# Mixture-of-experts tiles: rows gathered for three tiles at once, features on the partitions, in place of a gather and a turn for each tile

### What does this kernel compute?

```python
def moe_ffn(h, router_w, router_b, w_gate, w_up, w_down, s_gate, s_up, s_down):   # h (256, 1024) float32
    ...
    # 64 experts, each token takes 8 of them; row_tok lists the tokens of each expert, row_w their weights
    def expert_block(args):
        rows, e = args
        xb = h[rows]
        return (jax.nn.silu(xb @ w_gate[e]) * (xb @ w_up[e])) @ w_down[e]

    yb = lax.map(expert_block, (row_tok.reshape(n_blocks, MOE_BLOCK), block_e))
    routed = jnp.zeros((T, d), jnp.float32).at[row_tok].add(yb.reshape(P, d).astype(jnp.float32) * row_w[:, None])
    ...
```

### Which lines change?

The gather is done once for three tiles (nine times a layer). The token rows are now stationary (128 tokens x 128 features) and the one-hot columns of three tiles (384) move, so the result has the features on the partitions and no turn follows. Each of the eight feature blocks takes four products into one of two PSUM banks in turn; ScalarE copies the even blocks and VectorE the odd ones (128x384 each) to `XT`, which now fills the three rows of `bc`. VectorE writes a tile's one-hot three tiles ahead. The copies of gathered rows to `X` and the eight transposes of each tile are gone. The broadcast row that lay in `bc` has a buffer of its own.

```diff
--- before.py
+++ after.py
@@ -46,6 +46,7 @@
 RING = 6
 BIG = 1e30
 GU_PAIR = 8192
+BATCH = 3
 DN_PAIR = 4096
 
 
@@ -824,7 +825,9 @@
     m.hr = sb("hr", [P, 2, TT, D], F32R)
     m.gux = sb("gux", [P, GU_PAIR // 2])
     m.ys = sb("ys", [P, 2, D], F32R)
-    m.sr = sb("sr", [P, TT, P], F32R)
+    m.sr3 = sb("sr", [P, TT, BATCH * P], F32R)
+    m.sr = m.sr3[:, :, 0:P]
+    m.grow = sb("grow", [P, D])
     m.sb = sb("sb", [P, TT, P], BF16)
     m.st = sb("st", [P, T], F32R)
     m.rk = sb("rk", [P, TT, NB])
@@ -1149,12 +1152,11 @@
     L = str(layer)
     sem = lambda n: c.sem(n + L)
     s_ready, sb_ready = sem("s_ready"), sem("sb_ready")
-    x_ps, x_sb, xt_ps, xt_act, xt_dve = (sem(n) for n in ("x_ps", "x_sb", "ext_ps", "ext_act", "ext_dve"))
+    xt_ps, xt_act, xt_dve = (sem(n) for n in ("ext_ps", "ext_act", "ext_dve"))
     gu_ps, silu_done, slot_ps, wsl_ready, st_sb, act_ready = (sem(n) for n in ("gu_ps", "silu_done", "slot_ps", "wsl_ready", "st_sb", "act_ready"))
     at_ps, at_sb, y_ps, y_hi, y_lo, scat = (sem(n) for n in ("at_ps", "at_sb", "ey_ps", "y_hi", "y_lo", "scat"))
     ident = c.cst[:, C_ID:C_ID + P]
-    X = m.bc[:, 1, :]
-    XT = m.bc[:, 2, :].rearrange("p (k s) -> p k s", k=KD)
+    XT = m.bc[:].rearrange("p n d -> p (n d)").rearrange("p (k s) -> p k s", k=KD)
     scaled = m.actT[:, :, 0:P]
     plan = groups()
     last = len(plan) - 1
@@ -1165,7 +1167,7 @@
         @block.sync
         def _(sp):
 
-            sp.dma_start(m.bc[:, 0, :], bc_row(a, (3, 9)[layer])).then_inc(m.bc_landed, 16)
+            sp.dma_start(m.grow[:], bc_row(a, (3, 9)[layer])).then_inc(m.bc_landed, 16)
             for g, (col, n) in enumerate(plan):
                 if g < 2:
                     continue
@@ -1182,23 +1184,17 @@
 
         @block.tensor
         def _(pe):
-            def gather(g):
-
-                pe.wait_ge(s_ready, g + 1)
-                for h in range(2):
+            def gather(b):
+
+                pe.wait_ge(s_ready, BATCH * (b + 1))
+                for k in range(KD):
+                    if k >= 2:
+                        pe.wait_ge(xt_dve if k % 2 else xt_act, 4 * b + k // 2)
                     for part in range(2):
                         for t in range(TT):
-                            mm = pe.matmul(pt[:, 1 + h, :], m.sr[:, t, :], m.hr[:, part, t, 512 * h:512 * (h + 1)],
+                            mm = pe.matmul(pt[:, 1 + k % 2, 0:BATCH * P], m.hr[:, part, t, P * k:P * (k + 1)], m.sr3[:, t, :],
                                            start=part + t == 0, stop=part + t == 2)
-                    mm.then_inc(x_ps, 1)
-
-            def turn(g):
-
-                pe.wait_ge(x_sb, 2 * g + 2)
-                for k in range(KD):
-                    mm = pe.transpose(pt[:, 1 + k // 4, P * (k % 4):P * (k % 4 + 1)], X[:, P * k:P * (k + 1)], ident)
-                    if k % 4 == 3:
-                        mm.then_inc(xt_ps, 1)
+                    mm.then_inc(xt_ps, 1)
 
             def scatter(g):
 
@@ -1211,17 +1207,17 @@
                 mm.then_inc(scat, 1)
 
             gather(0)
-            turn(0)
             for g, (col, n) in enumerate(plan):
+                b, at0 = g // BATCH, P * (g % BATCH)
                 rows = [slice(P // n * i, P // n * (i + 1)) for i in range(n)]
                 own = range(before[g], before[g] + n)
-                pe.wait_ge(xt_act, g + 1)
-                pe.wait_ge(xt_dve, g + 1)
+                pe.wait_ge(xt_act, 4 * b + 4)
+                pe.wait_ge(xt_dve, 4 * b + 4)
                 for k in range(KD):
                     for i, at in enumerate(own):
                         if k == 0:
                             pe.wait_ge(m.gu_landed[at % GU_SLOTS], 16 * (at // GU_SLOTS) + 16)
-                        mm = pe.matmul(pt[rows[i], 0, :], XT[:, k, rows[i]], m.gu[at % GU_SLOTS][:, 512 * k:512 * (k + 1)],
+                        mm = pe.matmul(pt[rows[i], 0, :], XT[:, k, at0 + rows[i].start:at0 + rows[i].stop], m.gu[at % GU_SLOTS][:, 512 * k:512 * (k + 1)],
                                        start=k == 0, stop=k == KD - 1)
                 mm.then_inc(gu_ps, 1)
                 if g > 0:
@@ -1234,21 +1230,20 @@
                 for t in range(TT):
                     mm = pe.transpose(st[:, P * t:P * (t + 1)], m.sb[:, t, :], m.idb[:])
                 mm.then_inc(slot_ps, 1)
-                if g < last:
-                    gather(g + 1)
+                crossing = g < last and g % BATCH == BATCH - 1
+                if crossing:
+                    gather(b + 1)
                 pe.wait_ge(st_sb, g + 1)
                 pe.wait_ge(act_ready, g + 1)
                 for j in range(2):
                     mm = pe.transpose(pt[:, 3, P * j:P * (j + 1)], m.act[:, P * j:P * (j + 1)], ident)
                 mm.then_inc(at_ps, 1)
-                if g < last:
-                    turn(g + 1)
                 pe.wait_ge(at_sb, g + 1)
                 for at in own:
                     pe.wait_ge(m.dn_landed[at % DN_SLOTS], 16 * (at // DN_SLOTS) + 16)
                 for h in range(2):
-                    if h == 1 and g < last:
-                        pe.wait_ge(xt_dve, g + 2)
+                    if h == 1 and crossing:
+                        pe.wait_ge(xt_dve, 4 * b + 8)
                     for j in range(2):
                         for i, at in enumerate(own):
                             cols = slice(D * j + 512 * h, D * j + 512 * (h + 1))
@@ -1259,26 +1254,19 @@
 
         @block.scalar
         def _(act):
-            def take(g):
-                for h in range(2):
-                    act.wait_ge(x_ps, 2 * g + h + 1)
-                    signal(act, act.copy(X[:, 512 * h:512 * (h + 1)], pt[:, 1 + h, :]), x_sb, 2 * g + h + 1)
-
-            def take_turned(g):
-                act.wait_ge(xt_ps, 2 * g + 1)
-                signal(act, act.copy(XT[:, 0:4, :].rearrange("p k s -> p (k s)"), pt[:, 1, :]), xt_act, g + 1)
+            def take(b):
+                for k in range(0, KD, 2):
+                    act.wait_ge(xt_ps, KD * b + k + 1)
+                    signal(act, act.copy(XT[:, k, :], pt[:, 1, 0:BATCH * P]), xt_act, 4 * b + k // 2 + 1)
 
             take(0)
-            take_turned(0)
             for g in range(last + 1):
                 act.wait_ge(gu_ps, g + 1)
                 signal(act, act.activation(m.sg[:, 0:F], pt[:, 0, 0:F], ACT.Silu), silu_done, g + 1)
-                if g < last:
-                    take(g + 1)
+                if g < last and g % BATCH == BATCH - 1:
+                    take(g // BATCH + 1)
                 act.wait_ge(at_ps, g + 1)
                 signal(act, act.copy(scaled, pt[:, 3, 0:T].rearrange("p (j s) -> p j s", j=2)), at_sb, g + 1)
-                if g < last:
-                    take_turned(g + 1)
                 for h in range(2):
                     act.wait_ge(y_ps, 2 * g + h + 1)
                     act.copy(m.ys[:, 0, 512 * h:512 * (h + 1)], pt[:, 3 - h, :]).then_inc(y_hi, 1)
@@ -1287,18 +1275,23 @@
         @block.vector
         def _(dve):
 
-            def take_turned(g):
-                dve.wait_ge(xt_ps, 2 * g + 2)
-                signal(dve, dve.tensor_copy(XT[:, 4:8, :].rearrange("p k s -> p (k s)"), pt[:, 2, :]), xt_dve, g + 1)
-
-            signal(dve, own_place(dve, c, m, m.sr, slice(*two(plan, 0)), plan[0][1]), s_ready, 1)
+            def take(b):
+                for k in range(1, KD, 2):
+                    dve.wait_ge(xt_ps, KD * b + k + 1)
+                    signal(dve, dve.tensor_copy(XT[:, k, :], pt[:, 2, 0:BATCH * P]), xt_dve, 4 * b + k // 2 + 1)
+
+            def place(g):
+                i = g % BATCH
+                signal(dve, own_place(dve, c, m, m.sr3[:, :, P * i:P * (i + 1)], slice(*two(plan, g)), plan[g][1]), s_ready, g + 1)
+
+            for g in range(BATCH):
+                place(g)
             signal(dve, own_place(dve, c, m, m.sb, slice(*two(plan, 0)), plan[0][1]), sb_ready, 1)
-            take_turned(0)
+            take(0)
             weighed = 0
             for g, (col, n) in enumerate(plan):
-                if g < last:
-                    dve.wait_ge(x_ps, 2 * g + 2)
-                    signal(dve, own_place(dve, c, m, m.sr, slice(*two(plan, g + 1)), plan[g + 1][1]), s_ready, g + 2)
+                if g + BATCH <= last:
+                    place(g + BATCH)
 
                 dve.wait_ge(slot_ps, g + 1)
                 parts = pt[:, 3, T:T + 3 * n].rearrange("p (n b) -> p b n", b=n)
@@ -1486,7 +1480,7 @@
             ch.link(dve.reciprocal(m.nrm[:, 6:8], m.nrm[:, 4:6]))
             dve.wait_ge(m.bc_landed, 64)
             for t in range(TT):
-                ch.link(dve.scalar_tensor_tensor(out=m.bc[:, 1, :], in0=flat(t), scalar=m.nrm[:, 6 + t:7 + t], in1=m.bc[:, 0, :], op0=ALU.mult, op1=ALU.mult))
+                ch.link(dve.scalar_tensor_tensor(out=m.bc[:, 1, :], in0=flat(t), scalar=m.nrm[:, 6 + t:7 + t], in1=m.grow[:], op0=ALU.mult, op1=ALU.mult))
```

### Where does the old version spend its time?

One profiled execution on the slowest core, in us unless ns is written; L12 is line 12 of the kernel. 1 busy time (PEld: TensorE's weight loads), 2 busy tenths in 40 slices (PEclk: granted clock), 3 DMA queues, 4 the chain that ended last, 5 costly groups with the idle time before them and its releaser, 6 DMA issues. The chain is left out here.

```text
span 1697.9 us, 19845 instructions
## 1 busy us (share of the span) xinstructions
PE 1525.5 (90%) x7562; PEld 810.6 (48%) x7562; DVE 658.5 (39%) x1297; ACT 411.6 (24%) x714; POOL 3.7 (0%) x6
## 2 busy tenths in 40 slices
PE   4999999999779998998999958985999989989995
PEld 2656555666364443443444437634444434334441
DVE  2687777786052231131222228425222222222222
ACT  3333333333022121121122220122121212212221
POOL 0000000000000000000000000000000000000000
PEclk9999999999969999999999979996999999999997
DMA  9765666653236999999999916309499999999992
GB/s 376 275 233 239 260 249 231 238 225 151 106 133 256 425 426 425 425 420 425 425 405 427 423 75 268 81 0 390 190 418 425 426 424 423 427 425 402 427 425 106
DMA packets 58777, 531.96 MB, mean 313 GB/s; under 512 B 6885, under 2 KB 10405, under 8 KB 16058
## 3 DMA queue, kind: packets, MB, share of 16 engines
q1 hardware_dynamic: 58682, 530.68, 76.3%
HBM read 528.51 MB, written 2.14 MB: 313 GB/s over the span
## 5 line engine op out<-in xcount | busy, mean ns | idle before, releaser
L1224 PE MATMUL pt<-gu,bc 128*64 128x512 f32 (+2 forms) x1664 | 403.4, 611 | 24.6 <-DMA gu<-in_gate_up 22.8
L1224 PEld LDWEIGHTS pt<-gu,bc 128*64 128x64 f32 (+2 forms) x1664 | 131.0, 132 | 228.6 <-issue 191.0
L382 PE MATMUL pa<-hT,gu 128*128 128x512 f32 (+1 forms) x512 | 198.3, 543 | 1.9 <-ACT hT L581 1.9
L1307 DVE TENSOR_REDUCE wsl<-pt 64x1 f32<-64x3 f32 (+2 forms) x128 | 20.2, 158 | 461.6 <-PE pt L1235 459.0
L1224 PE MATMUL pt<-gux,bc 128*32 128x512 f32 (+1 forms) x384 | 177.8, 616 | 7.7 <-DMA gux<-in_gate_up 7.7
L1255 PE MATMUL pt<-dn,actT 128*64 128x512 f32 (+2 forms) x704 | 178.0, 607 | 1.0 <-ACT actT L1279 1.0
L382 PEld LDWEIGHTS pa<-hT,gu 128*128 128x128 f32 x512 | 97.1, 191 | 91.2 <-issue 86.9
L1319 DVE TENSOR_TENSOR ys<-pt,ys 128x512 fp32r<-128x512 f32 x108 | 74.7, 692 | 155.0 <-ACT ys L1284 155.0
L1275 ACT ACTIVATE sg<-pt 128x256 f32<-128x256 f32 x54 | 20.7, 384 | 406.9 <-PE pt L1224 406.9
L1209 PE MATMUL pa<-ys,st 128*128 128x512 f32 x432 | 116.6, 412 | 2.8 <-DVE ys L1319 2.8
L1191 PE MATMUL pt<-hr,sr 128*128 128x512 f32 x432 | 112.9, 403 | 2.6 <-DVE sr L1144 2.6
(11 more groups left out here) (320 smaller groups left out, 1570.4 us busy)
## 6 DMA issues: line engine op xcount, KB each, us to landing
gu<-in_gate_up SPq DMA_DIRECT2D x104, 2048.0 KB, 19.0
dn<-in_down SPq DMA_DIRECT2D x88, 1024.0 KB, 16.9
gux<-in_gate_up SPq DMA_DIRECT2D x24, 2048.0 KB, 17.0
hT<-in_down SPq DMA_DIRECT2D x40, 1024.0 KB, 16.8
dn<-in_ada_rest SPq DMA_DIRECT2D x28, 1024.0 KB, 16.8
gu<-in_w_in SPq DMA_DIRECT2D x7, 3072.0 KB, 10.7
gu<-in_ada_rest SPq DMA_DIRECT2D x12, 1024.0 KB, 10.1
decay<-cs_scr SPq DMA_DIRECT2D x16, 512.0 KB, 4.6
```

Source lines behind the costliest of these rows:

```text
L382: mm = pe.matmul(out[:, 0:2 * T - t0], w[:, k, :], c.hT[:, k, t0:2 * T], start=k == 0, stop=k == KD - 1)
L1224: mm = pe.matmul(pt[rows[i], 0, :], XT[:, k, rows[i]], m.gu[at % GU_SLOTS][:, 512 * k:512 * (k + 1)], start=k == 0, stop=k == KD - 1)
```

### What were the times without the change?

| | us |
|---|---|
| median of 3 runs (lowest, highest) | 1699.6 (1697.2, 1699.84) |
| profiled execution, its own time | 1699.96 |
| its span in the trace | 1697.9 |
| PE busy | 1525.5 (90%) |
| DVE busy | 658.5 (39%) |
| ACT busy | 411.6 (24%) |
| gate/up product L1224, idle before it for DMA (`gu`, `gux`) | 24.6 and 7.7 |
| ACT copy of gathered rows L1265, mean of one, 128x512 | 0.586 |
| DVE copy of turned rows L1292, mean of one, 128x512 | 0.692 |
| HBM read | 528.51 MB |

### What happened to the run time?

Slower: a run takes 2.6% more time than it did.

| | before | after |
|---|---|---|
| median of 4 runs, us | 1698.5 | 1741.4 |
| ratio of after to before, 95% interval | | 1.0256 [1.0237, 1.0275] |
| span of the profiled execution, us | 1697.9 | 1738.1 |
| PE busy, us | 1525.5 | 1521.7 |
| PE instructions | 7562 | 7274 |

A forecast was written before the change was run, and what follows sets the result against it. TensorE and the weight stream were taken as both nearly full. The TensorE-paced stretch and the stage start, partly absorbed, gave about +4.5 us a layer, +9 for both: 1708.5 us, range 1697 to 1722.

The forecast's parts named there:

- What bounds the stage: Expert stages, both layers: TensorE and weight stream nearly full; stream starves only near a stage's start and around 860 us.
- The short tile: Two of three tiles, without gather and turn: down product starts 1.2 us sooner, about 1.0 with four or two experts.
- The long tile: Every third tile: 32 products of 384 columns take 5.1 to 6.7 us, about 6.3; down product starts 3.5 us later.
- The TensorE-paced stretch: Tiles 16 to 25, no waits for weights, 16.5 us a tile: +1.5 us per three tiles, +4.5 us a layer.
- The start of a stage: Three one-hots and the long gather delay the first slot release by 3 us; about 2, less later gains, stay as DMA idle.
- The sum: Stretch and stage start together, some absorbed: about +4.5 us a layer, +9 for both; slower 0.68.

### Why the prediction missed

**The main cause.** The change takes work out of two waits of TensorE in each tile that has no gather (a short tile): 1.58 us for VectorE's activation in a tile of two experts, 0.52 us for ScalarE's copy of it. With the waits open, the granted clock falls from 2.4 to 1.2 GHz in the down product of 29 of the 54 tiles (38 are short); a two-expert down product takes 5.35 us instead of 3.65. With idle products put into the first wait and nothing else changed, no tile is slowed and the kernel takes 1717.5 instead of 1741.4 us; by the ratios to the kernel before (1.0256 and 1.0123) that is 1.33%, about 23 of the 43 us. The rest is mostly what the later three-tile gathers cost where they stand, between the slot products and the down product: with filled waits, leaving them out brings 1717.5 down to 1699.0 us, 1.10% or about 19 us. That leaves about 2 us above the kernel before (ratio 1.0013). The split depends on the order: with the later gathers taken out first the kernel falls to 1709.2 us, and filling the waits then brings 9 or 10 us. The weight stream limits sooner there: with the later gathers out and the waits filled, the gate/up product idles 48.7 us for weights against 24.6 before.

The Trainium skill, "TensorE: Matmul & The Clock Gate", section "A second HAM failure mode: psum-queue depth-cycling", tells of a kernel in which short idle times of TensorE between groups of products are frequent enough for the clock to oscillate. These traces agree: the fall came back in 29 tiles, behind first waits of 1.26 to 1.95 us and a second of 0.52 us.

**What bounds the stage.** The prediction said: the weight stream, except at the start of a stage and in a stretch of nine tiles (16 to 25) that TensorE paces. That was right for the kernel before. With the gathers after the first left out and the waits filled, the time does not fall below that of before (1699.0 against 1696.1 us). It was not right for the kernel after: at 16.9 us a short tile and 20.1 a long one (one with a three-tile gather), three tiles take 53.9 us against 49.4 before. An estimate of the stream's own pace: 64 experts of 3 MB at the 425 GB/s of full stretches are 474 us a layer, 52.6 for three of 27 tiles. So 53.9 is more than the stream hides, while two short tiles of 15.39 us and a long one of 20.36, as measured with filled waits, make 51.1, which is less. The stream starved at 600 to 620 us too (share 0.81), where it had been full.

**The short tile: the step that failed.** The prediction gave each short tile 1.0 us back. With its first wait filled a two-expert tile does take 15.39 us, 1.0 less than the 16.4 of before, and so does one of the change that kept its clock (966.74 to 982.13): the length at full clock was sized right. But the prediction took the idle time that it opened for free, since the down product started earlier all the same, and never asked what the clock does behind it. In the change a slowed short tile takes 16.93 us, a loss of 0.5 where a gain of 1.0 was forecast. The trace of before had this very case on view. The last tile of each layer has no gather and no turn behind it, so its waits are open, and its down product took 5.28 and 5.35 us, with the granted clock fallen to 0.50:

```profile
984.95 0.41 PE L1242 MATMUL pt<-cst,act 128*128 128x128 f32 x2 [1.58 <-DVE act L1312]
...
985.88 5.28 PE L1255 MATMUL pt<-dn,actT 128*64 128x512 f32 x16 [0.52 <-ACT actT L1279]
```

```profile
987.00:988.00 1.00, 1.00 (x5) 0.26 (x4) 0.00 (x0) 0.00 (x0) 0.00 (x0) 0.50 0.00 0
```

**The long tile.** Forecast: the long gather 6.3 us, the down product 3.5 us later. Measured: 6.78 us and 3.76 us later; the tile takes 20.08 us, 3.9 more than before. TensorE's weight loads waited for the copies of the two banks at four places, 0.20 to 0.34 us each, as forecast. This step held, a little short.

**The TensorE-paced stretch.** Forecast: +4.5 us a layer, three long tiles at +3.5 and six short ones at -1.0. Without the clock falls it grew by 6.1 us in each layer (148.1 to 154.2), about +3.9 and -0.9 a tile; with them by 12.0 in the first layer (148.1 to 160.1) and by 15.2 in the second.

**The start of a stage.** Forecast: the first tile 3 us later. From the shared expert's activation to the first tile's it takes 33.4 us instead of 28.2, 5.2 more (4.9 in the second layer). The 32 products of the gather took 8.3 us (516.36 to 524.7), where the gather and the turn of before took about 4.8 (516.46 to 521.29). Part of this is the clock again: TensorE had waited 2.21 us for VectorE's three one-hots, where it waited 1.28 us for one before, and the granted clock was 0.50 from 517 to 520, where it had stayed at 1.00. A long gather at full clock takes 6.78 us, so by estimate about 1.5 of the 5.2 us are the clock.

**The sum.** In the kernel with filled waits, counted from the shared expert's activation, tile 16 comes 6.9 and 4.4 us later than before in the two layers, and tile 25 13.0 and 10.4 us. The longer start (5.2 and 4.8) and the longer stretch (6.1 in each layer) are 22 of these 23 us, and the kernel takes 21 us more. That the start costs its full length is not shown by a run of its own: with the later gathers left out it is as long, but the shorter tiles make part of it up (tile 25 comes 2.0 and 4.6 us later). The forecast put 3 and 4.5 us a layer for the two and cut their sum to 4.5 for what the stream would absorb, 9 us in all, under half of what was measured; the other 23 us were a term that it did not have. The direction was right, the range (to 1722) too low.

### What carries over to other kernels?

Work that fills a wait of TensorE is not saved by taking it out: first find what the engine will do in its place, and if the answer is nothing, look in the trace for a place where it already idles as long, and read what the products behind it take there. When three gathers are merged, the sum of work falls but it stands in one piece in one tile's critical chain; look where that chain releases buffers. Where a stage is bound by the weight stream, as this one mostly is, less work on TensorE has no gain to offer and an uneven spread of it has a cost.

### What did the runs show of the hardware?

- In the change a tile without a gather has a first wait of 1.26, 1.58 or 1.95 us (one, two or four experts), 0.41 us of transposes and a second wait of 0.52 us, with dense products before and behind. The granted clock fell to 0.50 behind them in 5 of 6, 13 of 20 and 11 of 12 such tiles.
- With two products of 512 columns (0.71 us busy in the trace) in the second wait it fell in 0 of 6, 5 of 20 and 11 of 12. With the first wait filled and the second of 0.52 us open, in none.
- In the kernel before with the gather moved ahead of the slot products, the same first waits with 1.3 us of transposes right behind them (874.97 to 876.25) were followed by a fall in no tile of one or two experts and in 6 of 14 tiles of four.
- A one-expert tile that kept its clock (1.00) took 14.94 us (931.44 to 946.38); five others with the same waits, 1.26 and 0.52 us, fell to half clock and took 16.6 us.
- At the start of a stage a wait of 2.21 us was followed by about 3 us at a granted clock of 0.50, a wait of 1.28 us by none.
- Products whose output nobody reads paid for themselves: 8 of them, 2.09 us, in 38 tiles made the kernel about 23 us faster.
